# Reciprocals spread in one step, conv taps moved, and transpositions reordered in an encoder layer with experts

### What does this kernel compute?

```python
h = rms_norm(x, norm_mix) * (1 + scale1) + shift1
q, k, v, u = split(h @ w_in)                       # 8 query heads, 2 key/value heads of 64
q, k = rope(rms_norm(q, q_norm)), rope(rms_norm(k, k_norm))
attn = softmax(q @ k.T / 8) @ v                    # four query heads to a key/value head
a = val * sigmoid(gate)                            # val, gate = halves of u, 512 channels
conv = silu(layer_norm(depthwise_conv31(a) + conv_b))
x = x + gate1 * (concat(attn, conv) @ w_out)
h2 = rms_norm(x, norm_ffn) * (1 + scale2) + shift2
aff = softmax(h2 @ w_router)                       # 16 experts
g, idx = top_k(aff.T, n // 8)                      # 128 prompt tokens, 32 sample tokens each
for e in range(16):
    xe = h2[idx[e]]
    hid = silu(xe @ w_gate[e]) * (xe @ w_up[e])
    out[idx[e]] += (hid @ w_down[e]) * g[e]
y = x + gate2 * out
```

### Which lines change?

Four things change. In attention, the four spreading matmuls take the reciprocals themselves as their stationary operand and the identity as the moving one, so the transposition of the reciprocals and ScalarE's copy of it are dropped. The spreading then stands where the transposition stood. Eight of the long convolution's taps (two taps for each of four channel groups) move from ahead of the first maximum to the slots between the maxima. In the expert loop, the transposition of the next sample tokens moves from behind the sixth up chunk to directly behind the strips of the down weights. The second transposition of the hidden rows and that of the next prompt tokens move from behind the second down chunk to behind the fourth, directly ahead of the next expert's first strips. The wait for the low parts of the hidden rows moves behind these strips, and VectorE's split of chunk 19 moves ahead of the low parts of the hidden rows.

```diff
@@ -168,7 +168,6 @@
     probs_t = put("probs_t", [P, KC, QPK, P], F32, Z1 + 40960)
     mix_t = put("mix_t", [P, CC, TOK], F32, Z1 + 57344)
     inv_rows = put("inv_rows", [P, 2, P], F32, Z1 + 77824)
-    inv_t = put("inv_t", [QPK, P], F32, Z1 + 78848)
     sums = put("sums", [P, 2, QPK], F32, Z1 + 79360)
     inv = put("inv", [P, 2, QPK], F32, Z1 + 79392)
 
@@ -309,8 +308,6 @@
         turn_bank_free = sem("turn_bank_free")
         weighed = sem("weighed")
         sums_inverted = sem("sums_inverted")
-        inv_turned = sem("inv_turned")
-        inv_t_copied = sem("inv_t_copied")
         inv_spread = sem("inv_spread")
         inv_rows_copied = sem("inv_rows_copied")
         mixed = sem("mixed")
@@ -858,12 +855,6 @@
                     act.activation(probs_t[:, kk * half:kk * half + kk, h, :],
                                    bank(4 + half)[:, 0:kk * P].rearrange("p (k q) -> p k q", k=kk), ACT.Copy).then_inc(turn_bank_free, 1)
 
-            def inv_t_out(s):
-                act.wait_ge(inv_turned, s + 1)
-                if s:
-                    act.wait_ge(inv_spread, s)
-                act.activation(inv_t[:, :], bank(6 + s % 2)[0:QPK, 256:256 + P], ACT.Copy).then_inc(inv_t_copied, 1)
-
             def inv_rows_out(s):
                 act.wait_ge(inv_spread, s + 1)
                 if s:
@@ -896,13 +887,10 @@
                     elif s + 1 < STEPS:
                         exponent(n + QPK, 0, steps[s + 1][3])
                     if s and h == 1:
-                        inv_t_out(s - 1)
-                    if s and h == 3:
                         inv_rows_out(s - 1)
                     probs_out(n + h, h, nt)
             for k in range(3):
                 high_weights(k)
-            inv_t_out(STEPS - 1)
             high_weights(3)
             inv_rows_out(STEPS - 1)
             high_weights(4)
@@ -1286,16 +1274,12 @@
                                          start=(k == 0), stop=(k == nk - 1))
                 last.then_inc(weighed, 1)
 
-            def turn_inv(s):
+            def spread_inv(s):
                 pe.wait_ge(sums_inverted, s + 1)
-                pe.transpose(bank(6 + s % 2)[0:QPK, 256:256 + P], inv[:, s % 2, :], ident[:, :]).then_inc(inv_turned, 1)
-
-            def spread_inv(s):
-                pe.wait_ge(inv_t_copied, s + 1)
                 for h in range(QPK):
                     i, c = h % 2, h // 2
-                    last = pe.matmul(bank(6 + s % 2)[HD * i:HD * (i + 1), 256 + P * c:256 + P * (c + 1)], ident[0:QPK, h:h + 1].to_broadcast([QPK, HD]),
-                                     inv_t[:, :], start=True, stop=True)
+                    last = pe.matmul(bank(6 + s % 2)[HD * i:HD * (i + 1), 256 + P * c:256 + P * (c + 1)],
+                                     inv[:, s % 2, h:h + 1].to_broadcast([P, HD]), ident[:, :], start=True, stop=True)
                 last.then_inc(inv_spread, 1)
 
 
@@ -1309,17 +1293,14 @@
                     if n + h + 2 < HEADS_ALL:
                         scores(n + h + 2)
                     turn_probs(n + h, h, nt)
-                    if s and h == 2:
-                        spread_inv(s - 1)
                     if s and h == 0:
                         weigh(s - 1, 1)
-                        turn_inv(s - 1)
+                        spread_inv(s - 1)
                     if h == 2:
                         weigh(s, 0)
             weigh(STEPS - 1, 1)
-            turn_inv(STEPS - 1)
+            spread_inv(STEPS - 1)
             mean(2)
-            spread_inv(STEPS - 1)
             variance(2)
             pe.wait_ge(probs_ready, HEADS_ALL)
 
@@ -1528,9 +1509,9 @@
                 gate_up(e, 1, 4)
                 pe.wait_ge(hs_copied, e + 1)
                 strips(e, 2)
-                gate_up(e, 1, 5)
                 if more:
                     turn_xs(e + 1)
+                gate_up(e, 1, 5)
                 gate_up(e, 1, 6)
                 gate_up(e, 1, 7)
                 pe.wait_ge(y_p_ready, e + 1)
@@ -1538,15 +1519,14 @@
                 if more:
                     pe.wait_ge(xs_scaled, e + 2)
                 down(e, 1)
+                down(e, 2)
+                down(e, 3)
                 turn_hid(e, 1)
                 if more:
                     turn_x_rows(e + 1)
-                down(e, 2)
-                down(e, 3)
-                pe.wait_ge(hid_lo_ready, 2 * e + 2)
-                if more:
                     pe.wait_ge(y_s_ready, e + 1)
                     strips(e + 1, 0)
+                pe.wait_ge(hid_lo_ready, 2 * e + 2)
                 for k in range(4, KC):
                     down(e, k)
 
@@ -1759,16 +1739,15 @@
             dve.wait_ge(rotated, NT)
             n = n_turns[0] - 1
             dve.wait_ge(t_ready[n % 2], n // 2 + 1)
-            AHEAD = 7
+            AHEAD = 5
             centre(0)
             some_taps(2, 0, 2 * CC)
             centre(1)
             scale_span(0)
-            some_taps(2, 2 * CC, 5 * CC)
+            some_taps(2, 2 * CC, AHEAD * CC)
             dve.wait_ge(rows_turned, 2)
             mod_cols(1)
             scale_span(1)
-            some_taps(2, 5 * CC, AHEAD * CC)
 
 
             def maximum(n, h, nk):
@@ -1792,7 +1771,7 @@
 
                 dve.wait_ge(probs_ready, QPK * (s + 1))
                 if s >= 2:
-                    dve.wait_ge(inv_turned, s - 1)
+                    dve.wait_ge(inv_spread, s - 1)
                 dve.reciprocal(inv[:, s % 2, :], sums[:, s % 2, :]).then_inc(sums_inverted, 1)
 
             def mix(s):
@@ -2066,8 +2045,8 @@
                 split_low(e, 17)
                 up_rows(e, 1)
                 split_low(e, 18)
+                split_low(e, 19)
                 hid_low(e, 1)
-                split_low(e, 19)
                 if more:
                     x_scale(e + 1)
                     x_low(e + 1)
```

### What does the profiler show before the change?

One profiled execution on the slowest core, in us unless ns is written; L12 is line 12 of the kernel. 1 busy time (PEld: TensorE's weight loads), 2 busy tenths in 40 slices (PEclk: granted clock), 3 DMA queues, 4 the chain that ended last, 5 costly groups with the idle time before them and its releaser, 6 DMA issues.

```text
span 1525.9 us, 27103 instructions
## 1 busy us (share of the span) xinstructions
PE 1436.8 (94%) x10061; PEld 1078.4 (71%) x10061; DVE 1106.5 (73%) x1565; ACT 798.6 (52%) x1303; POOL 207.4 (14%) x211
## 2 busy tenths in 40 slices
PE   4999999978999999997499999999999999999996
PEld 1777787636888876785277777777777777777774
DVE  1258888988877877337677877778787787877874
ACT  2222222146778775223546666566665666655661
POOL 0022022100000001121102101221121211112110
PEclk9999999999999999998699999999999999999998
DMA  9400001363000001324788988999888998889861
GB/s 361 144 3 28 29 1 56 117 269 113 2 2 2 2 2 64 130 111 175 292 289 283 304 275 298 296 294 301 280 295 288 306 305 277 296 276 314 299 184 18
DMA packets 113682, 281.31 MB, mean 184 GB/s; under 512 B 10581, under 2 KB 16825, under 8 KB 110552
## 3 DMA queue, kind: packets, MB, share of 16 engines
q1 hardware_dynamic: 105944, 259.54, 48.5%
q0 software_dynamic: 7680, 20.98, 5.9%
HBM read 259.51 MB, written 20.97 MB: 184 GB/s over the span
## 4 chain that ended last, share of the span: by engine, by line
PE 89%; DVE 5%; ACT 2%; DMA 1%; POOL 1%; issue 1%; SPq 0%; DVEq 0%; ACTq 0%; POOLq 0%
PE banks L1453 12%; PE banks L1458 11%; PE banks L1454 11%; PE banks L1478 11%; PE banks L1133 9%; PE banks L1336 6%; PE banks L1144 6%; PE banks L1285 4%; PE banks L1260 4%; PE banks L1270 4%; DVE c_t L1678 2%; DMA ada<-in_ada_w 1%; PE banks L1511 1%; PE banks L1485 1%; PE banks L1297 1%
## 5 line engine op out<-in xcount | busy, mean ns | idle before, releaser
L2005 DVE TENSOR_TENSOR low<-raw,high 128x1024 fp32r<-128x1024 f32 x384 | 447.8, 1218 | 1.0
L984 ACT ACTIVATE high<-raw 128x1024 fp32r<-128x1024 f32 x384 | 380.9, 1053 | 8.0 <-issue 7.3
L1678 DVE SCALAR_TENSOR_TENSOR c_t<-a_t,taps,c_t 128x256 f32<-128x256 f32 (+2 forms) x360 | 215.1, 661 | 0.5
L1453 PE MATMUL banks<-high,x_hi 128*128 128x512 f32 x512 | 208.6, 407 | 0.0
L1454 PE MATMUL banks<-high,x_lo 128*128 128x512 f32 x512 | 200.2, 391 | 0.0
L1458 PE MATMUL banks<-low,x_hi 128*128 128x512 f32 x512 | 158.5, 391 | 1.1 <-DVE low L2005 1.1
L1133 PE MATMUL banks<-h_t,w_u 128*128 128x256 f32 x640 | 145.9, 386 | 2.9 <-ACT h_t L734 2.9
L1133 PEld LDWEIGHTS banks<-h_t,w_u 128*128 128x128 f32 x640 | 122.9, 195 | 19.2 <-DMA w_u<-in_w_in 3.1
L1453 PEld LDWEIGHTS banks<-high,x_hi 128*128 128x128 f32 x512 | 96.1, 188 | 32.8 <-issue 13.6
L1478 PE MATMUL banks<-raw,xs_t 128*32 128x256 f32 x2048 | 118.5, 384 | 0.0
L1776 DVE TENSOR_REDUCE negmax<-banks 128x1 f32<-128x1024 f32 (+1 forms) x80 | 84.9, 1063 | 42.5 <-PE banks L1260 42.3
(11 more groups left out here) (231 smaller groups left out, 2142.6 us busy)
## 6 DMA issues: line engine op xcount, KB each, us to landing
raw<-in_w_gate SPq DMA_DIRECT2D x128, 512.0 KB, 4.5
raw<-in_w_up SPq DMA_DIRECT2D x128, 512.0 KB, 5.8
raw<-in_w_down SPq DMA_DIRECT2D x64, 1024.0 KB, 4.9
ada<-in_ada_w SPq DMA_DIRECT2D x24, 1024.0 KB, 8.3
w_u<-in_w_in SPq DMA_DIRECT2D x4, 1024.0 KB, 18.3
x_in<-in_x_prompt SPq DMA_DIRECT2D x4, 1024.0 KB, 5.0
w_out_sb<-in_w_out SPq DMA_DIRECT2D x1, 4096.0 KB, 13.0
x_again<-in_x_prompt SPq DMA_DIRECT2D x4, 1024.0 KB, 6.3
```

The lines of the kernel that those rows point to most:

```text
L984: act.activation(high[c % RING][:, :], raw[ph][:, k, :], ACT.Copy).then_inc(hi_ready, 1)
L1453: pe.matmul(bank(b + h), s_hi_k, w_high[:, half], start=(k == 0), stop=False)
L1678: dve.scalar_tensor_tensor(out=c_t[s][:, c, :], in0=a_t[:, c, bass.ds(k + o, n)], scalar=taps[:, c, bass.ds(k, 1)], in1=c_t[s][:, c, :], o ...
L2005: dve.tensor_tensor(low[ph][:, k, :], raw[ph][:, k, :], high[c % RING][:, :].bitcast(F32), ALU.subtract).then_inc(lo_ready, 1)
```

### How fast was the old version?

| what | value |
|---|---|
| median of three runs | 1528.57 us (1525.14 to 1528.66) |
| the profiled execution's own time | 1527.66 us |
| its span in the trace | 1525.9 us |
| TensorE busy (PE) | 1436.8 us, 94% |
| VectorE busy (DVE) | 1106.5 us, 73% |
| ScalarE busy (ACT) | 798.6 us, 52% |
| mean granted TensorE clock | 0.973 |
| share of TensorE in the chain that ended last | 89% |

### What was predicted before the run?

TensorE was taken to bound the expert loop, about half of the span. The terms, 11 + 1.7 - 4.6 - 1.5 - 2 = +4.6 us, gave 1533 us, between 1520 and 1542, with a chance of 0.45 for slower by over 0.3%.

### Did it help?

About level: a run takes 0.44% more time than it did.

The changed kernel took 1532.4 us in the median of 8 runs (1531.44 to 1533.58), against 1526.2 us for the kernel before in 8 runs (1522.24 to 1528.82). The ratio is 1.0044, with a 95% interval of 1.0029 to 1.0059: slower by 6.2 us. The runs of the kernel before lie in two groups, at 1522.24 to 1525.14 and at 1527.25 to 1528.82 us, and the traced one (1527.66 us, at a mean granted clock of 0.973) belongs to the second; the changed kernel is slower than either. The profiled execution of the changed kernel took 1533.33 us, with a span of 1531.5 us.

What follows compares the result with a forecast made beforehand.

Steps and rivals of the forecast that it cites:

- The wait at the fifth down chunk: Expert loop: TensorE waits 1.1 us for VectorE's later split, net 0.75 us in each of 15 experts, 11 us in all.
- What merging the transpositions saves: Expert loop: fewer changes between kinds of matmul bring TensorE to the fifth down chunk some 0.35 us earlier, an allowance.
- The last expert: End of the expert loop: no strips to hide the hidden low parts behind, so another 1.7 us lost.
- The taps ahead of attention: Before the first maximum: moving eight taps away takes off about 4.6 us, plus 1.5 us for slower matmuls behind idle time.
- The taps inside attention: During attention: the moved taps fit into VectorE's gaps; no time was added for them.
- The spread reciprocals: In attention: spreading the reciprocals without the extra transposition saves 2 us over 20 steps.

### Why was the prediction right, and which terms were off?

The forecast was 1533 us and slower; measured was 1532.4 us. The main cause of the slower result is the new place of two transpositions in the expert loop, the second one of the hidden rows and the one of the next prompt tokens. With these two alone put back, the kernel took 1512.78 instead of 1532.4 us. That the forecast came within 1 us of the time is in part luck. It was reckoned from 1528.57 us, the median of three runs, and the kernel before had a median of 1526.2 us in eight: a change of +4.6 us was forecast, and +6.2 us was measured. And the gains ahead of the loop and the losses in it were each forecast too small by about 3 us, with opposite signs.

- **The wait at the fifth down chunk.** The forecast followed VectorE's chain: hidden low parts, scaling of the next tokens, their low parts, and the split of weight chunk 20 that the fifth down chunk needs, all of it two chunks later while TensorE hid it behind one strip pass only. It put the wait at 1.1 us in each of 15 experts. Measured: 0.90 us recorded as idle, 1.17 us by the starts of the matmuls around it. With VectorE's split of chunk 20 moved into the 2.92 us in which it idled ahead of that chain, and TensorE's order left as changed, these waits went and the kernel took 1515.89 us. So the mechanism is shown, and the size was right.
- **What merging the transpositions saves.** The forecast allowed 0.35 us for each expert, without a row for it. Measured: with the two transpositions put back and the sample tokens' one left behind the down strips, an expert took 47.19 us against 47.39 us, 0.19 us less. With all of them in their new places and the wait taken away by the earlier split, it took (1461.32 - 753.82) / 15 = 47.17 us, only 0.03 us less again. So the saving was 0.22 us, not 0.35 us, and the wait cost 1.20 us (48.37 against 47.17 us): the net loss was 0.98 us in each expert, not 0.75 us, and 14.8 us in 15 experts, not 11 us.
- **The last expert.** The forecast said 1.7 us, since no strips stand there to hide the hidden low parts behind. Recorded: one wait of 1.41 us; from its first strips over the up weights to its last matmul the last expert took 37.79 us instead of 36.43 us, 1.4 us more.
- **The taps ahead of attention.** The forecast took 4.6 us from ScalarE's idle time ahead of the first exponentials, and allowed 1.5 us for matmuls that run slower behind TensorE's idle time. Measured: the first exponentials started 4.46 us earlier, and the first weighing of the values 6.99 us earlier (354.11 against 361.10 us), so the second part was about 2.5 us. With the taps put back alone the kernel took 1538.31 us, 5.9 us more than the changed one, with two runs near 1536 and two near 1540.5 us. The granted clock of 345 to 360 us rose from 0.77 to 1.00.
- **The taps inside attention.** The forecast said that they fit into VectorE's gaps. They did: from the first to the last weighing of the values attention took 200.23 us with the taps in these gaps and 200.22 us without them. VectorE's idle time ahead of the maxima went from 42.5 us in the kernel before to 35.3 us.
- **The spread reciprocals.** The forecast put them at 2 us. With the expert loop put back, both edits in attention together gave 10.7 us; the trace shows 7.0 us of it at the start of attention. The spreading gave about 3.5 us: from the first to the last weighing of the values the kernel before took 202.84 us, and with the new spreading it was 200.22 us, with the taps in their old place; from there to the sums of squares for the convolution's layer norm it was 11.06 instead of 11.97 us. So this term was too small by 1.5 us.

The gains, 10.7 us against 8.1 us forecast, and the losses in the loop, 15.7 us by the kernel with the loop put back against 12.7 us forecast, were both larger by about 3 us, and their difference stayed near the forecast.

### What carries over to other kernels?

An operation on the busiest engine that is moved later to stand beside its like is paid for by the engine that works on its result: follow that engine's list from the moved operation to the next thing the busiest engine needs, and count what now has to fit between. If that engine idles just ahead of the moved operation, work that it owes anyway belongs into the gap: one split of 1.2 us in each expert, moved there, was worth 16.5 us over the loop. And work that stands between two stages on a second engine, as the eight taps did, can be paid for twice, in the wait itself (5.49 us of idle time on TensorE) and in a slower clock behind it (0.77 against 1.00).

### What did the runs show of the hardware?

- Transpositions set beside other small matmuls saved unequal amounts: 0.19 us for the eight of the sample tokens (32 partitions) set behind the strips, and 0.03 us for the twelve of 128x128 set ahead of them. The cause of the difference was not tried.
- The idle time that a trace puts beside a wait is shorter than what it cost: 0.90 us was recorded where the starts of the matmuls show 1.17 us, since a matmul's record (0.40 us) reaches past the start of the next one (0.23 us later), and the pair behind the wait ran 0.10 us longer.
- The same early stretch, 60 to 80 us, which no edit touches, ran at a granted clock of 0.91 in four of the six traced executions and of 1.00 in two (the loop put back, and the taps put back). In these two the first scores of attention started at 341.70 and 342.12 us, in the other four at 343.68 to 344.02 us. So a difference of about 2 us between single executions need not be an edit's.
